# Sample token's v branch and output projection on column groups of TensorE, its output between the last two blocks, last norm by quarters

### Which function is being tuned?

```python
def rmsnorm(x, g):
    x32 = x.astype(jnp.float32)
    y = x32 * lax.rsqrt(jnp.mean(x32 * x32, axis=-1, keepdims=True) + RMS_EPS)
    return (y * g.astype(jnp.float32)).astype(x.dtype)

def gmlp_mix(u, v, ln_g, ln_b, w_s, b_s):
    u = jax.nn.gelu(u, approximate=False)
    vn = layernorm(jax.nn.gelu(v, approximate=False), ln_g, ln_b)
    ...

def merge_out(x, o_a, z_a, o_b, z_b, g_a, g_b, w_proj_a, w_proj_b, w_out):
    ...
    mix = jax.nn.sigmoid(g_a) * y_a + jax.nn.sigmoid(g_b) * y_b
    return x + mix @ w_out        # w_out: 2048 x 2048

    # for prompt rows and for the sample token:
    q, k, v, qi, wi, ki, za, u, vb, zb, ga, gb = in_projection(x, norm_in_g[l], w_in[l])
    ...
    x = merge_out(...)
return rmsnorm(x, norm_f_g)
```

### Which lines change?

- The sample's 16 input columns get another place, with zeros behind them, so that 32 columns from chunk c on can be the stationary operand: column 0 of them is the sample's, the others give rows that nothing reads. The same is done for the columns that feed the output projection.
- The v branch issues, for each chunk, the two halves one after the other into partitions 0 to 31 and 32 to 63 of two banks. ScalarE's gelu of the second half reads partition 32 and its sum is taken by a separate copy.
- The output projection of the sample issues, for each chunk, the four quarters into partitions 0 to 31, 32 to 63, 64 to 95 and 96 to 127 of one bank. It stands between blocks 6 and 7, and its store is issued before block 7's.
- Block 7's norm is taken by quarters: squares and multiplication by the gain for each quarter as it comes, then the sum of four, the root, and the scaling by the reciprocal in two halves, one on VectorE and one on ScalarE.

```diff
@@ -158,7 +158,7 @@
     ones_row = small(o, 512, F32, parts=1); o += 512
     tbl = small(o, 64, F32); o += 64
     assert o <= BASE, o
-    hsT = smb[:, 0:16]
+    hsT = smb[:, 80:96]
     oazTs = smb[:, 16:24]
     obzTs = smb[:, 24:32]
     mixTs = smb[:, 32:48]
@@ -249,7 +249,7 @@
     valid = smx[:, 22:24]
     seln = smx[:, 24:28]
     rds = smx[:, 28:36]
-    cntb = smb[:, 80:84]
+    cntb = smb[:, 0:4]
 
     Ksel = [buf(146.5 + i * 0.5, 512) for i in range(2)]
     Vsel = [buf(147.5 + i * 0.5, 512) for i in range(2)]
@@ -515,6 +515,9 @@
 
     def pool_program(pool):
         pool.memset(tmask, 0.0)
+
+        pool.memset(smb[:, 75:80], 0.0)
+        pool.memset(smb[:, 96:128], 0.0)
         pool.memset(ones_row, 1.0)
         pool.memset(identf, 1.0).then_inc(const_pool.sem, const_pool.up("one"))
         pool.wait_ge(const_pool.sem, const_pool.at("one"))
@@ -658,10 +661,13 @@
         load_wo(1, 3)
         for i in range(OWN):
             pb = i % 2
+            if i == OWN - 1:
+                pool.wait_ge(fin_dve.sem, fin_dve.at(("s", "y")))
+                pool.dma_start(out=ys_o, in_=xs5).then_inc(out_ys.sem, out_ys.up(0))
             pool.wait_ge(fin_dve.sem, fin_dve.at((i, "y")))
+            if i == OWN - 1:
+                pool.wait_ge(fin_act.sem, fin_act.at((i, "y")))
             pool.dma_start(out=y_own[i * 128:(i + 1) * 128, :], in_=x5[pb]).then_inc(out_y[pb].sem, out_y[pb].up(i))
-        pool.wait_ge(fin_dve.sem, fin_dve.at(("s", "y")))
-        pool.dma_start(out=ys_o, in_=xs5).then_inc(out_ys.sem, out_ys.up(0))
 
 
     def pe_program(pe):
@@ -1070,9 +1076,11 @@
 
         pe.wait_ge(in_wvb.sem, in_wvb.at(1))
         pe.wait_ge(att_act.sem, att_act.at(len(atiles) - 1))
-        for hf in range(2):
-            for c in range(16):
-                ins = pe.matmul(ps[2 + hf][0:1, 0:512], lhsT=hsT[:, c:c + 1], rhs=wv3[:, c, hf * 512:(hf + 1) * 512], start=(c == 0), stop=(c == 15))
+        for c in range(16):
+
+            for hf in range(2):
+                ins = pe.matmul(ps[2 + hf][32 * hf:32 * hf + 32, 0:512], lhsT=smb[:, 80 + c:112 + c], rhs=wv3[:, c, hf * 512:(hf + 1) * 512],
+                                start=(c == 0), stop=(c == 15))
         ins.then_inc(gm_pe.sem, gm_pe.up(("vb", "s")))
         att_out(OWN - 1, 1)
         pe.wait_ge(gm_pool.sem, gm_pool.at("WsT"))
@@ -1121,6 +1129,8 @@
         def final(lhs_fn, banks, nparts, event):
             for gi in (0, 2, 3, 1):
                 pe.wait_ge(in_wo[gi].sem, in_wo[gi].at(3))
+                if event == OWN - 1 and gi == 1:
+                    pe.wait_ge(fin_dve.sem, fin_dve.at(("s", "x")))
                 for c in range(16):
                     if event == 0 and gi == 0 and c == 15:
                         pe.wait_ge(mix_dve.sem, mix_dve.at(("mix", 15)))
@@ -1137,8 +1147,14 @@
             if i >= 2:
                 pe.wait_ge(fin_dve.sem, fin_dve.at((i - 2, "x", 1)))
             final(lambda c, i=i: mixT3[:, c, i * 128:(i + 1) * 128], [0, 1, 2, 3] if i % 2 == 0 else [4, 5, 6, 7], 128, i)
-        pe.wait_ge(fin_dve.sem, fin_dve.at((OWN - 2, "x", 1)))
-        final(lambda c: mixTs[:, c:c + 1], [0, 1, 2, 3], 1, "s")
+            if i == OWN - 2:
+
+                pe.wait_ge(fin_dve.sem, fin_dve.at((OWN - 3, "x", 1)))
+                for c in range(16):
+                    for gi in range(4):
+                        ins = pe.matmul(ps[5][32 * gi:32 * gi + 32, 0:512], lhsT=smb[:, 32 + c:64 + c], rhs=v3(wo[gi][c // 4], 4)[:, c % 4, :],
+                                        start=(c == 0), stop=(c == 15))
+                ins.then_inc(fin_pe.sem, fin_pe.up(("s", 0)))
 
 
     def act_program(act):
@@ -1326,7 +1342,17 @@
             act.activation(out=junkv[0:nparts, :], in_=gvb[0:nparts, :], func=AF.Square, bias=stat[0:nparts, sidx + 2:sidx + 3],
                            accum_out=stat[0:nparts, sidx + 3:sidx + 4]).then_inc(gm_act.sem, gm_act.up((event, "sq")))
 
-        gelu_v(2, 1, 24, "s", None)
+
+        act.wait_ge(gm_pe.sem, gm_pe.at(("vb", "s")))
+        act.activation(out=gvb[0:1, 0:512], in_=ps[2][0:1, 0:512], func=AF.Gelu, accum_out=stat[0:1, 24:25])
+        act.activation(out=gvb[0:1, 512:1024], in_=ps[3][32:33, 0:512], func=AF.Gelu).then_inc(gm_act.sem, gm_act.up(("s", "half")))
+        act.wait_ge(gm_act.sem, gm_act.at(("s", "half")))
+        act.activation(out=junkv[0:1, 0:512], in_=gvb[0:1, 512:1024], func=AF.Copy, accum_out=stat[0:1, 25:26]).then_inc(
+            gm_act.sem, gm_act.up(("s", "gv")))
+        act.wait_ge(gm_act.sem, gm_act.at(("s", "gv")))
+        act.wait_ge(gm_dve.sem, gm_dve.at(("s", "mu")))
+        act.activation(out=junkv[0:1, :], in_=gvb[0:1, :], func=AF.Square, bias=stat[0:1, 26:27], accum_out=stat[0:1, 27:28]).then_inc(
+            gm_act.sem, gm_act.up(("s", "sq")))
         for i in range(OWN):
             gelu_v(2 * (i % 3), 128, 16, i, i - 1 if i >= 1 else "s")
         act.wait_ge(out_s.sem, out_s.at("gvs"))
@@ -1345,16 +1371,32 @@
 
         def final(xo_t, nparts, sidx, event):
             ss = stat[0:nparts, sidx:sidx + 1]
-            sd = stat[0:nparts, sidx + 1:sidx + 2]
-            act.wait_ge(fin_dve.sem, fin_dve.at((event, "x", 1)))
+            act.wait_ge(fin_dve.sem, fin_dve.at((event, "x") if event == "s" else (event, "x", 1)))
             act.activation(out=junk5[0:nparts, :], in_=xo_t, func=AF.Square, accum_out=ss).then_inc(fin_act.sem, fin_act.up((event, "ss")))
             act.wait_ge(fin_act.sem, fin_act.at((event, "ss")))
-            act.activation(out=sd, in_=ss, func=AF.Sqrt, scale=1.0 / D, bias=epsc[0:nparts, 0:1]).then_inc(fin_act.sem, fin_act.up((event, "sd")))
+            root(ss, nparts, sidx, event)
+
+        def root(ss, nparts, sidx, event):
+            act.activation(out=stat[0:nparts, sidx + 1:sidx + 2], in_=ss, func=AF.Sqrt, scale=1.0 / D, bias=epsc[0:nparts, 0:1]).then_inc(
+                fin_act.sem, fin_act.up((event, "sd")))
+
+        def final_last(xo_t, sidx, event):
+
+            for gi in (0, 2, 3, 1):
+                act.wait_ge(fin_dve.sem, fin_dve.at((event, "x", gi)))
+                act.activation(out=junk5[:, gi * 512:(gi + 1) * 512], in_=xo_t[:, gi * 512:(gi + 1) * 512], func=AF.Square,
+                               accum_out=stat[:, 12 + gi:13 + gi]).then_inc(fin_act.sem, fin_act.up((event, "sq", gi)))
+            act.wait_ge(fin_dve.sem, fin_dve.at((event, "ss")))
+            root(stat[:, sidx:sidx + 1], 128, sidx, event)
+            act.wait_ge(fin_dve.sem, fin_dve.at((event, "rs")))
+            act.activation(out=x5[(OWN - 1) % 2][:, 1024:2048], in_=xo_t[:, 1024:2048], func=AF.Copy, scale=stat[:, sidx + 2:sidx + 3]).then_inc(
+                fin_act.sem, fin_act.up((event, "y")))
 
         act.wait_ge(mix_dve.sem, mix_dve.at("mixTs"))
-        for i in range(OWN):
+        for i in range(OWN - 1):
             final(xo5[i % 2], 128, 4 * (i % 2), i)
         final(xos5, 1, 8, "s")
+        final_last(xo5[(OWN - 1) % 2], 4 * ((OWN - 1) % 2), OWN - 1)
 
 
     def dve_program(dve):
@@ -1848,17 +1890,63 @@
                 dve.wait_ge(fin_pe.sem, fin_pe.at((event, gi)))
                 dve.tensor_tensor(out=xo_t[:, gi * 512:(gi + 1) * 512], in0=ps[banks[gi]][0:nparts, 0:512], in1=xb[:, gi * 512:(gi + 1) * 512],
                                   op=ALU.add).then_inc(fin_dve.sem, fin_dve.up((event, "x", gi)))
+            scale_out(xb, xo_t, nparts, sd, rs, event)
+
+        def scale_out(xb, xo_t, nparts, sd, rs, event):
             dve.wait_ge(fin_act.sem, fin_act.at((event, "sd")))
             v = done(dve.reciprocal(out=rs, in_=sd))
             dve.wait_ge(self_dve.sem, v)
             dve.scalar_tensor_tensor(out=xb, in0=xo_t, scalar=rs, in1=gbc[0:nparts, :], op0=ALU.mult, op1=ALU.mult).then_inc(
+                fin_dve.sem, fin_dve.up((event, "y")))
+
+        def final_sample():
+
+            dve.wait_ge(in_xs.sem, in_xs.at(5))
+            dve.wait_ge(fin_pe.sem, fin_pe.at(("s", 0)))
+            for gi in range(4):
+                ins = dve.tensor_tensor(out=xos5[:, gi * 512:(gi + 1) * 512], in0=ps[5][32 * gi:32 * gi + 1, 0:512],
+                                        in1=xs5[:, gi * 512:(gi + 1) * 512], op=ALU.add)
+            ins.then_inc(fin_dve.sem, fin_dve.up(("s", "x")))
+
+        def final_last(xb, xo_t, banks, sidx, event, in_sem, in_at):
+
+            rs = stat[:, sidx + 2:sidx + 3]
+            dve.wait_ge(in_sem, in_at)
+            for gi in (0, 2, 3, 1):
+                cols = slice(gi * 512, (gi + 1) * 512)
+                dve.wait_ge(fin_pe.sem, fin_pe.at((event, gi)))
+                dve.tensor_tensor(out=xo_t[:, cols], in0=ps[banks[gi]][:, 0:512], in1=xb[:, cols], op=ALU.add).then_inc(
+                    fin_dve.sem, fin_dve.up((event, "x", gi)))
+                if gi == 0:
+
+                    scale_out(xs5, xos5, 1, stat[0:1, 9:10], stat[0:1, 10:11], "s")
+                if gi != 1:
```

(23 more changed lines are left out.)

### Where does the old version spend its time?

How to read it: one execution, slowest core, us unless ns; L and a number is a source line. 1 busy time by engine, 2 the same in 40 slices (tenths; PEclk the granted TensorE clock), 3 DMA queues, 4 the chain that set the end, 5 groups by cost and what they waited for, 6 DMA issues and landing times.

```text
span 1678.8 us, 29481 instructions; the slowest of 8 cores (1670.6 to 1678.8 us)
## 1 busy us (share of the span) xinstructions
PE 1529.4 (91%) x10579; PEld 759.3 (45%) x10786; DVE 864.9 (52%) x1467; ACT 763.1 (45%) x1153; POOL 157.3 (9%) x312
## 2 busy tenths in 40 slices
PE   4999998999988788998989889899899999999997
PEld 2666644445533343434334245454444444444443
DVE  3877710025777778586877979516511111111333
ACT  3766612100266787888989993463210111110111
POOL 1232221000010000000000000001011110010000
PEclk8999999999988999999999999999999999999999
DMA  8999546433122111112110013932166663442432
GB/s 201 275 254 252 164 76 100 89 63 63 28 48 48 20 39 20 38 20 39 20 38 2 20 20 58 183 113 69 32 122 117 115 125 70 76 76 47 167 151 101
DMA packets 41534, 149.30 MB, mean 89 GB/s; under 512 B 5657, under 2 KB 6188, under 8 KB 35119
## 3 DMA queue, kind: packets, MB, share of 16 engines
q0 software_dynamic: 28032, 89.68, 28.3%
q1 hardware_dynamic: 13362, 57.72, 11.2%
HBM read 192.97 MB, written 25.18 MB: 130 GB/s over the span
## 4 chain that ended last, share of the span: by engine, by line
PE 77%; DVE 8%; ACT 7%; issue 5%; DMA 3%; POOL 0%; DVEq 0%; ACTq 0%; POOLq 0%
PE psall L836 23%; PE psall L1127 7%; PE psall L911 7%; PE psall L1116 7%; PE psall L876 7%; PE psall L700 6%; DVE arena L1682 4%; PE psall L1056 3%; ACT arena L1236 3%; PE psall L999 3%; PE psall L982 3%; PE psall L892 3%; PE psall L983 2%; ACT arena L1253 2%; PE psall L701 2%
## 5 line engine op out<-in xcount | busy, mean ns | idle before, releaser
L836 PE MATMUL psall<-arena 128*128 128x512 bf16 x1761 | 435.3, 379 | 6.2 <-DVE arena L1456 1.5
L1682 DVE TENSOR_SCALAR_CACHE_REDUCE arena<-arena 128x512 uint8<-128x512 f32 (+7 forms) x128 | 334.2, 2611 | 14.2
L1236 ACT ACTIVATE arena<-psall 128x1024 bf16<-128x1024 f32 x288 | 284.2, 1026 | 59.7 <-PE psall L876 58.7
L911 PE MATMUL psall<-arena 128*128 128x512 bf16 x745 | 205.4, 385 | 3.9 <-ACT arena L1261 1.9
L876 PE MATMUL psall<-arena 128*128 128x512 bf16 x550 | 172.8, 396 | 33.2 <-ACT arena L1236 29.1
L1829 DVE TENSOR_TENSOR arena<-psall,arena 128x512 f32<-128x512 f32 x64 | 41.2, 686 | 280.8 <-PE psall L1117 280.8
L1253 ACT ACTIVATE arena<-psall 128x512 bf16<-128x512 f32 x288 | 169.4, 596 | 25.7 <-PE psall L983 9.4
L1341 ACT ACTIVATE arena<-psall 128x512 f32<-128x512 f32 x32 | 19.1, 597 | 304.9 <-PE psall L843 304.9
L836 PEld LDWEIGHTS psall<-arena 128*128 128x128 bf16 x1824 | 115.0, 97 | 94.1 <-issue 2.8
L700 PE MATMUL psall<-arena 128*128 128x512 bf16 x480 | 138.9, 382 | 11.1 <-ACT arena L1175 7.2
L843 PE MATMUL psall<-arena 128*128 128x1 bf16 x891 | 147.5, 166 | 0.3
(11 more groups left out here) (288 smaller groups left out, 1738.0 us busy)
## 6 DMA issues: line engine op xcount, KB each, us to landing
arena<-x_all SPq DMA_DIRECT2D x40, 1024.0 KB, 8.3
arena<-wfm POOLq DMA_DIRECT2D x80, 512.0 KB, 5.8
arena<-wout POOLq DMA_DIRECT2D x16, 512.0 KB, 7.0
y_own<-arena POOLq DMA_DIRECT2D x8, 1024.0 KB, 4.2
spill<-arena SPq DMA_DIRECT2D x24, 256.0 KB, 4.7
arena<-spill SPq DMA_DIRECT2D x3, 2048.0 KB, 16.6
knew<-arena POOLq DMA_DIRECT2D x32, 128.0 KB, 5.7
vnew<-arena POOLq DMA_DIRECT2D x32, 128.0 KB, 6.8
```

Source lines behind the costliest of these rows:

```text
L836: pe.matmul(ps[pa + hf][:, 0:512], lhsT=w3[:, c, :], rhs=hT3[:, c, hf * 512:(hf + 1) * 512], start=(c == 0), stop=(c == 15))
L911: pe.matmul(ps[banks[hf]][:, 0:512], lhsT=w3[:, c, :], rhs=hT3[:, c, hf * 512:(hf + 1) * 512], start=(c == 0), stop=(c == 15))
L1236: act.activation(out=Rb[n % 4], in_=psall[:, pa * 512:(pa + 2) * 512], func=AF.Relu).then_inc(idx_act.sem, idx_act.up(n))
L1682: v = done(dve.tensor_scalar(out=jnk3[:, 0:span], in0=accs[i % 2][:, 0:span], scalar1=TC[:, k:k + 1], scalar2=None, op0=ALU.is_ge, op1=ALU ...
```

### What were the times without the change?

| | |
|---|---|
| time, median of 3 runs | 1677.8 us (1677.47 to 1680.4) |
| the profiled execution's own time | 1679.81 us |
| its span, core 4, the slowest of 8 | 1678.8 us |
| spans of the 8 cores | 1670.6 to 1678.8 us |
| granted TensorE clock of the cores | 0.973 to 0.978 |
| TensorE busy | 1529.4 us (91% of the span) |
| VectorE busy | 864.9 us (52%) |
| ScalarE busy | 763.1 us (45%) |
| chain that ended last: TensorE's share | 77% |
| chain: output projections, line 1127 | 7% |

### What was predicted before the run?

TensorE was taken to bound both the sample's v branch and its output projection. Savings of 3.0 us at the v branch and 8.3 in the tail sum to 11.3, giving 1666.5 us, range 1664.0 to 1671.5.

### What happened to the run time?

The edit saved 0.68% of the run time.

The changed kernel takes 1667.75 us (median of 10 runs) where the kernel before takes 1677.84 us (median of 10): ratio 0.9932, 95% interval 0.992 to 0.9943, which is 9.6 to 13.4 us off, 11.4 in the middle.

A forecast was written before the change was run, and what follows sets the result against it.

The forecast's parts named there:

- matmuls of different column groups stream at the same time: Sample's v branch and output projection: if weight loads and issue keep up, four matmuls fit in little over one 0.216 us pass.
- The size of this term: Sample's matmuls: output projection 4.5 us (3.5 if perfect) instead of about 13.85, v branch 4.0 instead of 7.07.
- What is saved at the v branch arrives at the end: V branch: saves 3.0 us; the norm chain behind it shifts too, starting from the attention output TensorE makes next.
- VectorE and no longer TensorE sets the last add: After block 6: TensorE done at about +18.4 us, VectorE's last add at +19.6, a little behind TensorE.
- The halves of the last scaling: Block 7's norm: halves side by side take about 1.2 us, half of 2.34, ending at +22.8.
- The store that ends last is larger: End of kernel: 1 MB store from +23.4 us lands in 4.2, where the sample's row took 1.7; end +27.8.
- The sum: Whole kernel: v branch saves 3.0 us and tail 8.3, together 11.3.
- The strongest counter-case: Sample's matmuls: groups run serially, loads exposed, 0.3 us per matmul; projection 19, v branch 9.6, time 1686 us; slower 0.03.

### Why was the prediction right?

The prediction was 1666.5 us with a range of 1664.0 to 1671.5; 1667.75 was measured.

**Main cause: matmuls of different column groups stream at the same time.** This step held. A column group is the set of 32 PSUM partitions that a result goes to. The sample token's 64 output matmuls of 512 columns took 13.92 us when all went to one column group and 3.57 us in four; the 32 matmuls of its v branch took 7.01 and 3.57 in two. With everything else of the change in place but one group for all, the kernel was as slow as before (mean span of the cores granted 0.970 or more 1673.6 against 1673.7 us, ratio 1.0016, 0.997 to 1.0063).

The size of this term was off. The prediction took 4.5 us for the projection and 4.0 for the v branch, allowing for weight loads and issue; both took 3.57. Each set of four or two cost one pass of 512 columns, 0.223 us against 0.216 for a single matmul. This made the v branch save 3.4 instead of 3.0.

The 4.5 us also did not follow from what it was argued from. Eight loads and matmuls of 129 columns in 0.79 us, "under 0.1 each", were said to let four fit in little over one pass of 0.216. Four at 0.099 are 0.40 us, nearly two passes, and sixteen such sets would make 6.3 us. That the estimate landed within 1 us is partly luck. The trace of the kernel before has a better row for it: four such matmuls of 0.218 us each take 0.39 us together, so one starts every 0.057 us.

```profile
1120.17 0.39 PE L999 MATMUL psall<-arena 128*128 128x129 bf16 x4 [0.34 <-ACT arena L1253]
```

```profile
L999 PE MATMUL psall<-arena x4: 218/218/220, 1120.2 to 1120.3; 128*128 128x129 bf16 x4
```

That is the rate the changed kernel reached, one matmul every 0.056 us (3.57 / 64). Its loads show 0.097 us each in the trace and start every 0.05 us, so their times overlap and do not add up. The projection's loads and matmuls after, core 4 (least, median and greatest ns, then first and last start):

```profile
L1155 PEld LDWEIGHTS psall<-arena x64: 93/97/98, 1637.1 to 1640.2; 128*32 128x32 bf16 x64
L1155 PE MATMUL psall<-arena x64: 379/379/390, 1637.1 to 1640.4; 128*32 128x512 bf16 x64
```

The Trainium skill, "TensorE: Matmul & The Clock Gate", section "Part 3: Packing small matmuls", describes this packing and gives 2.38 times for three tiles of 32 columns and 512 streamed; here it was 3.90 times for four (13.92 / 3.57) and 1.96 for two, so in a row of 16 packs this case comes closer to the full factor.

**What is saved at the v branch arrives at the end.** Right. The kernel before with the v branch alone on two column groups had a mean span 3.2 us lower. In its trace the branch is 3.4 us shorter, and so is the way from its start to the end of the span; TensorE's longest wait behind it, on the layer norm, stays at 4.1 us.

**In the tail, from block 6's last add to the end of the span, VectorE and no longer TensorE sets the last add.** Right. TensorE's part fell by 10.35 us, but the last add started only 8.89 us earlier. With block 7's norm taken in one piece, where that add does wait for TensorE, it started 1.35 us sooner than with the quarters, where VectorE was alternating adds and multiplications with ScalarE's squares. This is also why the 0.9 us by which the projection was mis-sized does not show here. Counted from block 6's last add, the prediction put the end of the last add at 19.6 us (19.5 measured), the end of the scaling at 22.8 (22.6), the end of all at 27.8 (27.4). The halves of the last scaling were taken as 1.2 us each; ScalarE's took 1.15 and VectorE's 0.75, so ScalarE's set it.

**The store that ends last is larger.** Right: block 7's 1 MB took 4.24 us from its issue to the end, where the sample's 8 KB took 1.9. This gives back 2.34 us.

**The sum.** 3.0 + 8.3 = 11.3 was predicted; the traces show 3.4 + 8.7 = 12.1, and the ratio of the runs 11.4 (9.6 to 13.4). The tail's 8.7 divides, by kernels that have only parts of the change, into 6.0 for the column groups with the projection left last, 1.9 for putting it between the last two blocks, and 0.8 for the norm by quarters. The last two need the first: with one group for all, the tail was 36.35 us, not shorter than before. Both of its terms were low by 0.4 us, so nothing cancelled. The medians of all ten runs, 1667.75 and 1677.84, differ by 10.1 us; those of the runs that the ratio uses, 1666.43 and 1677.8, by 11.4. The 0.7 us between 11.4 and 12.1 lie within the interval of the ratio.

**The strongest counter-case** was that the column groups run one after another with their weight loads exposed, 0.3 us per matmul and 1686 us. The four groups took 0.056 us per matmul, and the kernel with one group for all shows that even matmuls that do go one after another with 32-column loads take 0.218 us.

### What carries over to other kernels?

A matmul with one stationary column cost a full pass of its 512 streamed columns here (0.216 us). Where there are several such matmuls on the same input column, send each result to another group of 32 partitions, chunk by chunk: four of them then cost one pass together (0.223 us). Then look again at what ends last: here TensorE gave up 10.35 us in the tail and 6.0 arrived, until the small item was moved away from the end, ahead of a block that hides its norm. Splitting a last norm into quarters pays at its end (2.2 us less from the last add to the scaled block) but costs where the adds must share their engine with the multiplications (1.35 us), so most of it can go again; and count the store that ends last, as moving work can put a larger one there.

### What did the runs show of the hardware?

- Column groups were nearly free of overhead: 64 weight loads of 32 columns and 64 matmuls of 512 columns in 3.57 us, one per 0.056 us, where the same 64 in one group take 13.92. A load shows 0.097 us, but the loads started every 0.05 us and did not hold the matmuls up; in one group they did not either (0.218 us per matmul, against 0.216 with loads of one column).
- VectorE's scaling of 128 x 1024 f32 values by one scalar per partition took 0.75 us, while its scaling with a second tensor took 2.35 for 2048, that is 1.18 per 1024.
- A row of one partition costs as much as 128: 0.68 against 0.69 us for the add of 512 columns, 1.91 for either square, 2.34 against 2.35 for either scaling. So for these instructions the single token is as dear as a block, and what the change saves on it there is only its place.
